# The heads' sums of squares as two rounded passes over high and low parts, four k-tiles into the next tile

## What was changed

The squares are stored twice: as fp32 in `rv` and rounded in `sq_hi`. VectorE subtracts the two into `sq_lo`. The sum over partitions becomes two rounded passes (ones times `sq_hi`, ones times `sq_lo`) that accumulate in one PSUM bank, in place of one fp32 product. The sums move from ahead of the third k-tile to ahead of the fifth (k == 4), and TensorE waits there for VectorE's copies into `ro`, which follow the subtractions in VectorE's queue.

```diff
+        sq_hi = at("sq_hi", H0, [P, T], F32R)
+        sq_lo = at("sq_lo", H0 + 2080, [P, T], F32R)
...
             def mixed_and_squares(k):
-                if k == 2:
+                if k == 4:
                     squares(NH - 1)
                 mixed_split(k)
...
                 def squares_before(k):
-                    if k == 2:
+                    if k == 4:
                         squares(i - 1)
...
             def squares(i):
                 for n, cols in enumerate((slice(0, NP_), slice(NP_, T))):
-                    pe.wait_ge(s_sq, 2 * i + 1 + n)
-                    pe.wait_ge(s_xd, TAKES * i + bank_free(20 + n))
-                    mm(B[:, head_bank(20 + n), 0:cols.stop - cols.start], ones[:, :], rv[:, cols]).then_inc(s_xp, 1)
+                    pe.wait_ge(s_xd, TAKES * i + taken(18 + n))
+                    out = B[:, head_bank(20 + n), 0:cols.stop - cols.start]
+                    mm(out, ones[:, :].bitcast(F32R), sq_hi[:, cols], stop=False)
+                    mm(out, ones[:, :].bitcast(F32R), sq_lo[:, cols], start=False).then_inc(s_xp, 1)
...
                 act.wait_ge(s_xp, FILLS * i + 19)
-                act_fn(rv[:, 0:NP_], B[:, 0, :], ACT.Square).then_inc(s_sq, 1)
+                act_fn(rv[:, 0:NP_], B[:, 0, :], ACT.Square)
+                act_fn(sq_hi[:, 0:NP_], B[:, 0, :], ACT.Square).then_inc(s_sq, 1)
                 if last:
                     mixed(5, 6)
                 act.wait_ge(s_xp, FILLS * i + 20)
-                act_fn(rv[:, NP_:T], B[:, 1, 0:NS], ACT.Square).then_inc(s_sq, 1)
+                act_fn(rv[:, NP_:T], B[:, 1, 0:NS], ACT.Square)
+                act_fn(sq_hi[:, NP_:T], B[:, 1, 0:NS], ACT.Square).then_inc(s_sq, 1)
...
                 dve.wait_ge(s_sq, 2 * i + 1)
+                dve.wait_ge(s_xd, e0 + taken(17))
+                v.tensor_tensor(sq_lo[:, 0:NP_], rv[:, 0:NP_], sq_hi[:, 0:NP_].bitcast(F32), ALU.subtract)
                 v.tensor_copy(ro[:, 0:NP_], B[:, full(18), :]).then_inc(s_xd, 1)
                 if final:
                     mixed_low(0)
                     mixed_low(1)
                 dve.wait_ge(s_sq, 2 * i + 2)
+                dve.wait_ge(s_xd, e0 + taken(17))
+                v.tensor_tensor(sq_lo[:, NP_:T], rv[:, NP_:T], sq_hi[:, NP_:T].bitcast(F32), ALU.subtract)
                 v.tensor_copy(ro[:, NP_:T], B[:, full(19), 0:NS]).then_inc(s_xd, 1)
```

## The program it belongs to

```python
def finish(x, attn_o, ret_o, gr, w_out, norm2_g, w_up, w_down, final_norm_g):
    b, n, _ = x.shape
    rn = ret_o * lax.rsqrt(jnp.mean(jnp.square(ret_o), -1, keepdims=True) + EPS)   # mean over 128 features
    rg = rn.reshape(b, n, RET_HEADS * RET_DV) * jax.nn.silu(gr.astype(jnp.float32))
    mixed = jnp.concatenate([attn_o.astype(x.dtype), rg.astype(x.dtype)], -1) @ w_out
    ...
```

## The kernel as it stood

| what | value |
|---|---|
| median of three runs | 2270.03 us (2266.76 to 2270.76) |
| profiled execution, own time | 2271.48 us |
| its span, first to last instruction | 2269.7 us |
| mean granted TensorE clock | 0.992 |
| PE busy | 2226.6 us, 98% |
| DVE busy | 1547.3 us, 68% |
| ACT busy | 1026.1 us, 45% |
| POOL busy | 1041.2 us, 46% |
| share of the chain that ended last: PE, DVE, DMA, ACT | 90%, 4%, 2%, 1% |
| fp32 sums of squares (`psum<-rv,ones`), first and last start | 332.0 and 753.0 us |

### Profiler output for the unedited kernel

The page is one execution under the profiler, slowest core; times in us unless marked ns, Lnnn a source line. Parts: engine busy times, 40 slices in busy tenths (PEclk is TensorE's granted clock), DMA queues, the critical chain, the costliest instruction groups (busy, mean ns, idle before and its releaser), DMA issues.

```text
span 2269.7 us, 45048 instructions
## 1 busy us (share of the span) xinstructions
PE 2226.6 (98%) x17914; PEld 2186.4 (96%) x17914; DVE 1547.3 (68%) x2069; ACT 1026.1 (45%) x1310; POOL 1041.2 (46%) x793
## 2 busy tenths in 40 slices
PE   8999999999999999999999999999999999999997
PEld 7999899999998999999999999999999999999997
DVE  5789366666665644777777777777767667666687
ACT  5452233232222333556666666666443443444454
POOL 3534233333333444545544455444554544554553
PEclk9999999999999999999999999999999999999998
DMA  6535144433334345357766677667866666755632
GB/s 232 147 87 147 52 99 98 97 94 94 95 96 135 121 121 155 94 166 202 205 192 193 193 201 210 191 194 234 287 231 218 196 209 207 238 190 181 204 110 85
DMA packets 459565, 368.62 MB, mean 162 GB/s; under 512 B 20274, under 2 KB 422898, under 8 KB 458866
## 3 DMA queue, kind: packets, MB, share of 16 engines
q1 hardware_dynamic: 448850, 346.85, 51.9%
q10 hardware_dynamic: 10544, 19.38, 2.8%
HBM read 287.80 MB, written 77.80 MB: 161 GB/s over the span
## 4 chain that ended last, share of the span: by engine, by line
PE 90%; DVE 4%; DMA 2%; issue 1%; ACT 1%; SPq 0%; POOL 0%; ACTq 0%; DVEq 0%; POOLq 0%
PE psum L783 58%; PE psum L741 31%; PE psum L780 1%; DMA w_raw<-in_w_in_dram 1%; DMA bs<-hidden_blocks 1%; DMA x_in<-in_x_prompt_dram 1%; DVE psum L2165 0%; ACT w_hi L1540 0%; DVE xr L1787 0%; DVE rg L1817 0%; DVE ndiag L2417 0%; DVE x_lo L2236 0%; DMA w_raw<-in_w_out_dram 0%; POOL w_lo L673 0%; DVE a_lo L1797 0%
## 5 line engine op out<-in xcount | busy, mean ns | idle before, releaser
L702 POOL TENSOR_TENSOR w_lo<-raw,w_hi 128x512 fp32r<-128x512 f32 x512 | 669.2, 1332 | 651.1 <-ACT w_hi L1540 645.3
L783 PE MATMUL psum<-bs,w_hi 128*128 128x260 f32 x3584 | 646.2, 283 | 2.3 <-DVE xr L2289 1.4
L673 POOL TENSOR_TENSOR w_lo<-w_raw,w_hi 128x512 fp32r<-128x512 f32 (+1 forms) x268 | 357.9, 1358 | 551.7 <-ACT w_hi L1291 551.4
L741 PE MATMUL psum<-a_hi,w_hi 128*128 128x260 f32 (+2 forms) x2016 | 588.5, 292 | 6.3 <-DVE a_lo L2029 3.4
L741 PE MATMUL psum<-a_hi,w_lo 128*128 128x260 f32 (+2 forms) x2016 | 578.2, 287 | 0.0
L741 PE MATMUL psum<-a_lo,w_hi 128*128 128x260 f32 (+2 forms) x2016 | 576.7, 286 | 0.0
L783 PEld LDWEIGHTS psum<-bs,w_hi 128*128 128x128 f32 x3584 | 552.2, 188 | 3.6 <-issue 3.1
L783 PE MATMUL psum<-bs,w_lo 128*128 128x260 f32 x1792 | 506.1, 282 | 0.0
L741 PEld LDWEIGHTS psum<-a_hi,w_hi 128*128 128x128 f32 (+1 forms) x2016 | 379.5, 188 | 13.8 <-issue 8.9
L741 PEld LDWEIGHTS psum<-a_lo,w_hi 128*128 128x128 f32 (+1 forms) x2016 | 379.4, 188 | 2.6 <-issue 1.9
L741 PEld LDWEIGHTS psum<-a_hi,w_lo 128*128 128x128 f32 (+1 forms) x2016 | 379.4, 188 | 0.0
(11 more groups left out here) (335 smaller groups left out, 3577.8 us busy)
## 6 DMA issues: line engine op xcount, KB each, us to landing
raw<-in_w_up_dram SPq DMA_DIRECT2D x128, 512.0 KB, 6.4
raw<-in_w_down_dram SPq DMA_DIRECT2D x128, 512.0 KB, 4.7
bs<-hidden_blocks SPq DMA_DIRECT2D x56, 1040.0 KB, 8.4
w_raw<-in_w_in_dram SPq DMA_DIRECT2D x100, 512.0 KB, 3.7
hidden_blocks<-hc_hi SPq DMA_DIRECT2D x32, 910.0 KB, 4.5
hidden_blocks<-hc_lo SPq DMA_DIRECT2D x32, 910.0 KB, 8.5
w_raw<-in_w_out_dram SPq DMA_DIRECT2D x32, 512.0 KB, 4.1
x_transposed<-xr ACTq DMA_DIRECT2D x2, 2080.0 KB, 7.1
```

The lines of the kernel that those rows point to most:

```text
L673: last = nc.gpsimd.tensor_tensor(w_lo[:, slot, part, 0:cols], w_raw[:, raw, part, 0:cols], w_hi[:, slot, part, 0:cols].bitcast(F32), ALU.s ...
L702: last = nc.gpsimd.tensor_tensor(w_lo[:, ring(n), part, :], raw[:, b, part, :], w_hi[:, ring(n), part, :].bitcast(F32), ALU.subtract)
L741: last_mm = nc.tensor.matmul(out[:, half, :], w[:, slot, k, 0:cols], a[:, k0 + k, tokens], start=(first and k == 0 and part == 0), stop=(l ...
L783: return nc.tensor.matmul(out, lhsT, rhs, start=start, stop=stop, skip_group_check=True)
```

## A guess before measuring

TensorE was taken to bound the kernel where the change acts. The terms were -2.8 us (heads 0 to 6) + 1.9 us (head 7) = -0.9 us, giving 2269.1 us, range 2265.5 to 2272.3 us.

## Measured

New time over old: 1.0029, so close to no change.

The changed kernel takes 2275.92 us (2272.90 to 2279.08) where the kernel before takes 2269.76 us (2266.76 to 2271.05) beside it: a ratio of 1.0029, 95% interval 1.0020 to 1.0038, so 6.2 us slower.

The account below looks back on a forecast made before the run.

Parts of the forecast that it names:

- That saves 0.4 us a head, 2.8 us over seven: Heads 0 to 6, TensorE's queue: the squares' sums fall from 1.00 us to some 0.6 us, saving 2.8 us in all.
- the chain of waits lies on TensorE's matmuls through the heads: Heads' stage: TensorE bounds the kernel there, so the squares' length in its queue counts in full, once per head.
- with 0.3 us to spare: Heads 0 to 6: VectorE's copy ends at 449.9 us, TensorE asks for it at 450.2 us, so no wait.
- The strongest way to slower: VectorE's copies come 1 us later than worked out; TensorE waits 0.7 us in each of seven heads; time near 2274.1 us.
- The delay of the closing chain: Head 7: VectorE's closing chain moves with the end of the squares, by some 2.6 us.
- The last head's loss: Head 7: output tile starts 1.2 us later, TensorE runs at the 1.2 GHz level; about 1.9 us lost.
- its own terms, 2.6 less 0.8 us: Head 7: closing chain some 2.6 us later; its last low part had 0.8 us to spare before the product needing it.

## Looking back

### Why the prediction was wrong

The prediction was 2269.1 us, no difference that matters: 2.8 us saved in seven heads, 1.9 us lost in the last one. Slower by over 0.2% had a chance of 0.10. The measured time was 2275.92 us, 6.2 us above the kernel before.

The main cause: each head's closing chain on VectorE (norm, gate, the head's row of `mix`), which the change makes later, releases SyncE's loads of the next weights. ScalarE rounds these weights ahead of its copies for the next head's rotated keys, and so the keys reach TensorE too late. Counted from VectorE's eviction of the gate, the closing row starts after 16.36 us in place of 15.80 us, while the sums hold TensorE 0.39 us less a head. In two traces of the changed kernel TensorE waits 3.5 and 8.4 us for the rotated keys, against 2.4 us in the trace of before. With two more weight units loaded ahead of SyncE's wait for the closing row, and nothing else altered, these waits are gone and every period from one head to the next is 58.1 us. The same edit makes the kernel before faster too (by 9.1 us), so the difference of the two counts: with the early loads the change costs 1.4 us, within the spread of the runs, in place of 6.2 us.

Point by point:

- "That saves 0.4 us a head, 2.8 us over seven" is the step that failed. The sums did shrink, from 1.00 to 0.61 us, but the saving assumed that nothing in a head other than TensorE's own queue sets the period. In the kernel before nothing else does in the first six periods, but with little to spare: the rotated keys are ready 0.33 to 0.68 us ahead of TensorE. Moving the old sums by two k-tiles, with no other edit, delays the closing row by 0.95 us and takes the periods from 58.40 to 59.44 us and more, and the time up by 7.3 us. Where the weights are early the saving is real, 58.12 against 58.40 us, but 0.28 us a head and not 0.39 us; where the other 0.11 us go stays open.
- The premise that the chain of waits lies on TensorE's matmuls through the heads did not hold in the last head even before the change. There the chain ran from the closing row over three weight loads to the rotated keys, for which TensorE waited 2.4 us:

```profile
693.88 0.71 DVE mix L2128
...
696.84 8.75 DMA w_raw<-in_w_in_dram
...
709.43 7.87 DMA w_raw<-in_w_in_dram
...
721.01 3.98 DMA w_raw<-in_w_out_dram
...
729.24 0.71 DVE rk L2049
...
730.07 0.58 PE psum L780 x2
```

- That TensorE would find VectorE's copies of the retention output ready at the fifth k-tile, with 0.3 us to spare, was right: no wait shows there. The strongest way to slower was put on this wait, and so on the wrong one.
- The delay of the closing chain was counted, but for the last head alone, where TensorE reads its result for the output projection. In the other heads the closing row also releases SyncE. SyncE's wait for it, 154.6 us over seven heads in the trace of before, showed that the chain ended late for SyncE in every head; nobody asked what stood behind that wait in SyncE's queue.
- The last head's loss was right in size: 1.9 us expected (its own terms, 2.6 less 0.8 us, give 1.8 us), 2.1 us by the trace. Some of that is luck: the output projection's first product starts 1.7 us later in place of 1.2 us, and from there the sums end after 6.1 us in place of 6.6 us, so two misses of 0.5 us cancel. This loss is not what decided the result: with the last head put back as before, the kernel was still 7.0 us slower than the kernel before.

Open is the exact size: the loss in the heads differs between executions (1.2 us and 7.9 us in the two traces) with how long single weight loads take, and no second trace of the kernel before was taken.

### What to carry to other kernels

When work is moved later on a side engine, list everything that the end of its chain releases, the DMA queues above all, and follow each release to the busy engine; here one late semaphore in SyncE's program held up all the loads behind it. A row of equal periods at the busy engine's rate says that the other paths end in time, not by how much. By how much is read as the gap between the end of the other path and its reader, here 0.33 to 0.68 us; and the one period out of the row, 63.80 us, was where that path already ended late. Where weight loads stand behind a wait that they do not need, loading them ahead of it can be worth more than trimming the busy engine: here 9.1 us on the kernel before (5.3 us of them seen in traces), against 0.28 us a head for the shorter sums.

### What the runs showed of the hardware

Counted from the eviction of the gate, VectorE's chain behind the sums starts 1.1 us later in the changed kernel (6.4 us in place of 5.3 us) but its closing row only 0.56 us later. Between lie VectorE's elementwise steps of the Newton iteration, which take longer while GpSimd subtracts. In the timeline of the changed kernel, with GpSimd's subtraction of the same time:

```profile
454.23 3.00 POOL L675 TENSOR_TENSOR w_lo<-w_raw,w_hi 128x512 fp32r<-128x512 f32 x2 [7.61 <-ACT w_hi L1294]
454.89 1.19 DVE L1773 TENSOR_TENSOR rq<-rv,rk 128x520 f32<-128x520 f32 x1
456.12 1.67 DVE L1774 TENSOR_TENSOR rq<-rq,rk 128x520 f32<-128x520 f32 x1
457.82 0.43 DVE L1775 TENSOR_SCALAR rq<-rq 128x520 f32<-128x520 f32 x1
458.29 0.70 DVE L1776 TENSOR_TENSOR rk<-rk,rq 128x520 f32<-128x520 f32 x1
```

The two products beside GpSimd's work take 1.19 and 1.67 us, the one after it 0.70 us. In the last head, where GpSimd does nothing in that stretch, the same four steps take 0.69, 0.70, 0.43 and 0.70 us. Before, GpSimd's work fell on the last two steps, which took 1.41 and 1.67 us; now some 0.5 us less is lost. The Trainium skill, SBUF — State Buffer, section Who interferes with whom, says that VectorE's second port pair is shared with GpSimd under an exclusive lock; the rows agree as far as they go.

A weight load that goes out right behind the load of the state lands in 9.16 us, later ones of the same chain in 3.66 and 3.61 us. With two more weight units loaded ahead of SyncE's wait, the sixth and seventh unit go out ahead of the state's load and land in 3.7 and 3.8 us, and the eighth, now right behind it, in 9.1 us. The Trainium skill, DMA: Bandwidth & Descriptors, section Issuing engines are not separate DMA queues, says that transfers interleave on the same DMA engines whoever issued them; the longer landing agrees with that, though no run here left the state's load out.

A wait of TensorE can cost more than its length. In the second trace of the changed kernel, behind a wait of 3.4 us for the rotated keys, the granted clock was 0.51, the 1.2 GHz level, from 380.0 to 383.5 us, and the small products up to the next large one took 5.38 us; behind the next head's wait of 1.06 us it was 1.00, the 2.4 GHz level (439.8 to 443.5 us), and they took 3.71 us.
